# Matmuls planned as units, and samples and meta tokens of the first pooling handled behind its second block

### Which function is being tuned?

```python
def multiscale_pool_mix(xn, prev, w_pool, scale):
    ext = jnp.concatenate([prev.astype(xn.dtype), xn], axis=1).astype(jnp.float32)
    cs = jnp.concatenate([jnp.zeros((b, 1, D_MODEL), jnp.float32), jnp.cumsum(ext, axis=1)], axis=1)
    end = p + jnp.arange(t) + 1
    for g, w in enumerate(POOL_WINDOWS):      # 2, 4, 8, 16
        start = jnp.maximum(end - w, 0)
        ...
        groups.append(s / cnt[None, :, None])
    diff = (pooled - xn...)
    mixed = jnp.einsum('btgc,gcd->btgd', diff, w_pool).reshape(b, t, D_MODEL)
    return mixed * scale, ext[:, -POOL_BUF:].astype(xn.dtype)

def trunk(h, pos, pool_prev, ret_prev, chunked):
    for i in range(DEPTH):                    # pooling in layer 0, retention in layer 1
        xn = rmsnorm(h, norm_mix[i])
        ...
        h = h + mix
        h = h + swiglu(rmsnorm(h, norm_ffn[i]), w_ffn_gate[i], w_ffn_up[i], w_ffn_down[i])
```

### What does the change do?

Matmuls that belong together are held back and recorded as one operation of the planner: pairs and threes in the chunks of retention, fours in the projections and in the transposes of the gate. Their instructions then stand next to each other on TensorE, the waits of all stand ahead of the first, and one signal follows the last. In the first pooling the columns of samples and meta tokens are taken out of block 0's output; their output is made by `p0_late`, after block 1, and the sample sums (`p0_sample`) are recorded there too. The loads at the start are put in another order, and two of them (the second part of the constants, the copy of earlier rows) come behind the pooling.

```diff
+        held = []
+
+        def pe_hold(fn, reads, writes, cost, go):
+
+            assert not held or held[0][2] == writes
+            held.append((fn, reads, writes, cost))
+            if not go:
+                return
+            parts = list(held)
+            del held[:]
+
+            def run(h):
+                ins = None
+                for p in parts:
+                    ins = p[0](h)
+                return ins
+            rd = []
+            for p in parts:
+                rd.extend(k for k in p[1] if k not in rd)
+            P.op('pe', run, reads=rd, writes=writes, cost=sum(p[3] for p in parts))
+
+        def mm(out, lhsT, rhs, start, stop, reads, writes, unit=1, more=False):
             passes = 4 if rhs.dtype == F32 else 1
-            return P.op('pe', lambda h: h.matmul(out, lhsT=lhsT, rhs=rhs, start=start, stop=stop), reads=reads, writes=writes,
-                        cost=passes * max(_free(out), 64) / 2.4 + 1.3)
-
-        def tr(out, in_, ident, reads, writes):
-            return P.op('pe', lambda h: h.transpose(out, in_, ident), reads=reads, writes=writes, cost=max(_free(out), 64) / 2.4 + 1.3)
+            pe_hold(lambda h: h.matmul(out, lhsT=lhsT, rhs=rhs, start=start, stop=stop), reads, writes,
+                    passes * max(_free(out), 64) / 2.4 + 1.3, (stop and not more) or len(held) == unit - 1)
+
+        def tr(out, in_, ident, reads, writes, unit=1):
+            pe_hold(lambda h: h.transpose(out, in_, ident), reads, writes, max(_free(out), 64) / 2.4 + 1.3,
+                    len(held) == unit - 1)
...
         xl = [load_x(A, FIRST[0][0], *FIRST[0])]
-        pvl = P.dma('sp', [(PV[:, 0, :], sp_prev[0:128, :]), (PV[0:112, 1, :], sp_prev[128:240, :])], writes=pvk, semkey='pv')
         xl.append(load_x(A, FIRST[1][0], *FIRST[1]))
-        xl.extend([load_x(A, c0, c0, n, after=xl[0:1]) for (c0, n) in FIRST[2:]])
-        gate.update({1: xl[1:2], 2: xl[2:3], 3: xl[3:4], 4: xl[3:4]})
+        xl.append(load_x(A, FIRST[2][0], *FIRST[2], after=xl[0:1]))
+        pvl = P.dma('sp', [(PV[:, 0, :], sp_prev[0:128, :]), (PV[0:112, 1, :], sp_prev[128:240, :])], writes=pvk, semkey='pv',
+                    after=xl[1:2])
+        xl.append(load_x(A, FIRST[3][0], *FIRST[3], after=xl[2:3]))
+        gate.update({1: [pvl], 2: xl[3:4], 3: [1], 4: [2]})
         w_issue()
-        cf2l = P.dma('sp', [(cf[:, NCF1:NCF], cfd[:, NCF1:NCF])], writes=['cf2'], after=xl[3:4])
-        P.dma('sp', [(nps_prev[:, :, :], sp_prev.rearrange("(b j) d -> b j d", j=15)[:, 1:15, :])],
-              semkey='o_npsprev', is_out=True, after=[cf2l])
...
-            pw[b] = rms_stats(c0, n)
+            pw[b] = rms_stats(c0, n, buf=(accB[0], 'accb') if b == 2 else None)
...
         def p0_sample():
-            nrows(xs[:], ['xs'], 0, 0)
...
+        def p0_late(wp, wk):
+
+            pb, pk = PO.take()
+            for cm in range(8):
+                g, m = cm // 2, cm % 2
+                for kc in range(2):
+                    mm(pb[:, cm * 32:(cm + 1) * 32], wp[:, g, kc, m * 128:(m + 1) * 128], B.b(2 * g + kc, 1, 0, 32), kc == 0, kc == 1,
+                       wk + B.bk(2 * g + kc, 1, 0, 32), [pk])
+            tmp = aff[:].rearrange("p a b -> p (a b)")[:, 0:256].rearrange("p (c n) -> p c n", c=8)
+            ak = [k for c in range(8) for k in A.fk(c, 0, 32)]
+            h32 = A.f3()[:, 0:8, 0:32]
+            tt('dve', tmp, pb[:, 0:256].rearrange("p (c n) -> p c n", c=8), bc_n(cf[:, C_PS:C_PS + 8], 32), ALU.mult,
+               [pk, 'cf'], ['aff'])
+            PO.free()
+            tt('dve', h32, h32, tmp, ALU.add, ak + ['aff'], ak)
+            aact(xn[:, 0:8, 0:32], h32, ACT.Square, ak, [k for c in range(8) for k in xk(c, 0, 32)])
+
         def p0_out(b, g, wp, wk):
             c0, n = FIRST[b]
+            if b == 0:
+                c0, n = 32, n - 32
...
                         mm(pg[:, 0:n], wv[:, k, fc * 128:(fc + 1) * 128], xn[:, k, c0:c0 + n], k == 0, k == 7,
-                           wk + xk(k, c0, n), [pgk])
+                           wk + xk(k, c0, n), [pgk], 4)
...
-                            mm(psU[:, c, :], kd[:, c * 128:(c + 1) * 128], va, True, True, kdk + vk, PU)
+                            mm(psU[:, c, :], kd[:, c * 128:(c + 1) * 128], va, True, True, kdk + vk, PU, 2, c == 0)
...
         p0_norm(0)
+        nrows(xs[:], ['xs'], 0, 0)
         p0_meta()
+        p0_norm(1)
+        p0_block(0)
+        p0_norm(2)
+        p0_block(1)
+        p0_norm(3)
         p0_sample()
-        for b in range(last + 1):
-            if b < last:
-                p0_norm(b + 1)
-            else:
-                nrows(halo[:], [('halo', c) for c in range(8)], 1040, last)
-            p0_block(b)
-            if b < last:
-                p0_f(b)
-            else:
-                norm_soon(A, C_NF0, b, FIRST[b][0], FIRST[b][1], 'F00')
+        p0_late(wp, wk)
+        p0_f(0)
+        p0_f(1)
+        p0_block(2)
+        nrows(halo[:], [('halo', c) for c in range(8)], 1040, last)
+        p0_block(3)
+        p0_f(2)
+        norm_soon(A, C_NF0, last, FIRST[last][0], FIRST[last][1], 'F00')
         wrel(wprec)
-        P.dma('sp', [(cs[:, 0, :], csd[0, :, 0:NA]), (cs[:, 1, :], csd[1, :, 0:NA])], writes=csk, semkey='cs')
+        csl = P.dma('sp', [(cs[:, 0, :], csd[0, :, 0:NA]), (cs[:, 1, :], csd[1, :, 0:NA])], writes=csk, semkey='cs')
+        cf2l = P.dma('sp', [(cf[:, NCF1:NCF], cfd[:, NCF1:NCF])], writes=['cf2'], after=[csl])
+        P.dma('sp', [(nps_prev[:, :, :], sp_prev.rearrange("(b j) d -> b j d", j=15)[:, 1:15, :])],
+              semkey='o_npsprev', is_out=True, after=[cf2l])
```

More of the change, by code:

```diff
@@ L717, in act @@
             return P.op('act', fn, reads=reads, writes=writes, cost=cost)
-        def mm(out, lhsT, rhs, start, stop, reads, writes):
-            passes = 4 if rhs.dtype == F32 else 1
-            return P.op('pe', lambda h: h.matmul(out, lhsT=lhsT, rhs=rhs, start=start, stop=stop), reads=reads, writes=writes,
-                        cost=passes * max(_free(out), 64) / 2.4 + 1.3)
-        def tr(out, in_, ident, reads, writes):
-            return P.op('pe', lambda h: h.transpose(out, in_, ident), reads=reads, writes=writes, cost=max(_free(out), 64) / 2.4 + 1.3)
+        held = []
[16 more added lines that the diff above has]
+        def mm(out, lhsT, rhs, start, stop, reads, writes, unit=1, more=False):
+            passes = 4 if rhs.dtype == F32 else 1
+            pe_hold(lambda h: h.matmul(out, lhsT=lhsT, rhs=rhs, start=start, stop=stop), reads, writes,
[3 more added lines that the diff above has]
+                    len(held) == unit - 1)
         def tt(eng, out, a, b, op, reads, writes):
@@ L805, in square, with rms_root @@
             return o, ok
-        def rms_root(pb, pk, n):
-            r, rk = rstdR.next()
+        def rms_root(pb, pk, n, buf=None):
+            r, rk = buf if buf else rstdR.next()
             first = aact(r[:, 0:n], pb[:, 0:n], ACT.Ln, [pk, 'epsb'], [rk], bias=epsb[:, 0:1])
@@ L830, in last_sum, with rms_stats @@
             tt('pool', out, x[0], x[1], ALU.add, x[2], outk)
-        def rms_stats(c0, n, tiles=range(8)):
+        def rms_stats(c0, n, tiles=range(8), buf=None):
             bank = SX
@@ L836, in rms_stats @@
                 mm(pb[:, 0:n], onesb[:], xn[:, c, c0:c0 + n], c == tiles[0], c == tiles[-1], ['onesb'] + xk(c, c0, n), [pk])
-            out = rms_root(pb, pk, n)
+            out = rms_root(pb, pk, n, buf)
             bank.free()
@@ L1097, in go @@
                             mm(pb[:, 0:n], wp[:, g, kc, m * 128:(m + 1) * 128], dfb[:, kc, 0:n], kc == 0, kc == 1,
-                               wk + [('dfb', kc)], [pk])
+                               wk + [('dfb', kc)], [pk], 2)
                         hadd(B, cm, c0, n, pb, pk, cf[:, C_PS + cm:C_PS + cm + 1])
@@ L1130, in go @@
                         mm(pg[:, 0:n], wv[:, k, fc * 128:(fc + 1) * 128], xn[:, k, c0:c0 + n], k == 0, k == 7,
-                           wk + xk(k, c0, n), [pgk])
+                           wk + xk(k, c0, n), [pgk], 4)
                     for k in range(8):
                         mm(pu[:, 0:n], wv[:, k, 256 + fc * 128:256 + (fc + 1) * 128], xn[:, k, c0:c0 + n], k == 0, k == 7,
-                           wk + xk(k, c0, n), [puk])
+                           wk + xk(k, c0, n), [puk], 4)
                     sg, sgk = sgR.next()
@@ L1149, in go @@
                         mm(pb[:, 0:n], wv[:, kc, mmi * 128:(mmi + 1) * 128], C.b(hc, hs, c0, n), kc == 0, kc == nk - 1,
-                           wk + C.bk(hc, hs, c0, n), [pk])
+                           wk + C.bk(hc, hs, c0, n), [pk], 4)
                     hadd(T, m, c0, n, pb, pk)
@@ L1248, in gn_gate @@
             for e4 in range(4):
-                tr(pv[:, e4, 0:n], on[0:n, e4 * 128:(e4 + 1) * 128], identb[0:n, 0:n], [onk, 'identb'], [pgk])
+                tr(pv[:, e4, 0:n], on[0:n, e4 * 128:(e4 + 1) * 128], identb[0:n, 0:n], [onk, 'identb'], [pgk], 4)
```

(22 more changed lines are left out.)

### What did one profiled run look like?

The page is one execution under the profiler, slowest core; times in us unless marked ns, Lnnn a source line. Parts: engine busy times, 40 slices in busy tenths (PEclk is TensorE's granted clock), DMA queues, the critical chain, the costliest instruction groups (busy, mean ns, idle before and its releaser), DMA issues.

```text
span 1644.7 us, 32433 instructions; the slowest of 8 cores (1629.8 to 1644.7 us)
## 1 busy us (share of the span) xinstructions
PE 1581.0 (96%) x10775; PEld 1002.9 (61%) x10775; DVE 885.0 (54%) x1650; ACT 665.3 (40%) x1174; POOL 610.2 (37%) x921
## 2 busy tenths in 40 slices
PE   5899999999999998999999999999999999999996
PEld 4666666555565555666666666665555655666665
DVE  4822222855656782888374444576567657422225
ACT  5511022354433763444374535465454445220124
POOL 5300002557847671222140111134588578000014
PEclk9999999999999999999999999999999999999998
DMA  8544344243236568475769998967533331544413
GB/s 211 107 70 86 68 75 77 52 78 65 51 66 142 106 179 211 103 180 148 169 163 222 219 246 222 222 177 216 152 73 78 78 65 27 116 78 79 80 35 105
DMA packets 55746, 201.30 MB, mean 122 GB/s; under 512 B 6688, under 2 KB 21024, under 8 KB 45840
## 3 DMA queue, kind: packets, MB, share of 16 engines
q0 software_dynamic: 15840, 103.82, 37.4%
q1 hardware_dynamic: 39600, 95.07, 17.1%
q10 hardware_dynamic: 144, 0.35, 0.1%
HBM read 256.69 MB, written 47.25 MB: 185 GB/s over the span
## 4 chain that ended last, share of the span: by engine, by line
PE 85%; DMA 5%; DVE 3%; POOL 2%; issue 2%; ACT 1%; DVEq 0%; SPq 0%; POOLq 0%; ACTq 0%
PE pb L721 77%; PE po L721 3%; DMA nrs<-U 2%; DMA U<-sret 2%; PE psU L721 2%; PE sx L721 2%; PE sx L725 1%; DMA hC<-sp_prev 1%; PE psU L1299 1%; POOL accb L730 0%; DVE U L733 0%; DVE hB L733 0%; PE po L1337 0%; POOL aff L730 0%; ACT L741 0%
## 5 line engine op out<-in xcount | busy, mean ns | idle before, releaser
L721 PE MATMUL pb<-xn,wring 128*128 128x352 bf16 (+3 forms) x5856 | 914.8, 308 | 14.5 <-DVE hC L730 7.9
L721 PEld LDWEIGHTS pb<-xn,wring 128*128 128x128 bf16 x5856 | 562.4, 98 | 308.1 <-issue 28.3
L721 PE MATMUL pb<-hC,wring 128*128 128x352 bf16 (+4 forms) x2576 | 411.3, 305 | 2.1 <-DVE hB L730 1.9
L730 DVE TENSOR_TENSOR hC<-pb,sg 128x352 bf16<-128x352 f32 (+3 forms) x270 | 136.3, 508 | 352.1 <-PE pb L721 341.9
L721 PEld LDWEIGHTS pb<-hC,wring 128*128 128x128 bf16 x2576 | 245.7, 98 | 123.6 <-issue 8.9
L741 ACT ACTIVATE sg<-pb 128x352 bf16<-128x352 f32 (+3 forms) x270 | 120.6, 451 | 471.7 <-PE pb L721 454.8
L721 PE MATMUL pb<-wring,xn 128*128 128x512 bf16 (+1 forms) x544 | 155.1, 379 | 0.0
L157 POOL DMA_DIRECT2D wring<-w_gu x44 | 24.6, 560 | 313.3 <-PE pb L721 311.3
L730 POOL TENSOR_TENSOR accb<-accb,sq 128x352 f32<-128x352 f32 (+2 forms) x108 | 94.4, 874 | 81.1 <-ACT sq L741 57.4
L730 DVE TENSOR_TENSOR hB<-pb,hB 128x352 f32<-128x352 f32 (+4 forms) x152 | 73.3, 494 | 81.2 <-PE pb L721 79.1
L730 DVE TENSOR_TENSOR hA<-pb,hA 128x352 f32<-128x352 f32 (+1 forms) x144 | 72.4, 512 | 68.8 <-PE pb L721 68.3
(11 more groups left out here) (155 smaller groups left out, 1680.1 us busy)
## 6 DMA issues: line engine op xcount, KB each, us to landing
wring<-w_gu POOLq DMA_DIRECT2D x44, 1024.0 KB, 10.5
U<-sret SPq DMA_DIRECT2D x60, 512.0 KB, 6.5
nrs<-U SPq DMA_DIRECT2D x60, 512.0 KB, 9.0
wring<-w_in POOLq DMA_DIRECT2D x24, 1024.0 KB, 10.5
wring<-w_d POOLq DMA_DIRECT2D x16, 768.0 KB, 9.0
wring<-w_d POOLq DMA_DIRECT2D x16, 640.0 KB, 11.1
wring<-w_out POOLq DMA_DIRECT2D x8, 1024.0 KB, 10.0
hA<-xT SPq DMA_DIRECT2D x2, 1408.0 KB, 14.8
```

What stands on the lines that cost most here:

```text
L721: return P.op('pe', lambda h: h.matmul(out, lhsT=lhsT, rhs=rhs, start=start, stop=stop), reads=reads, writes=writes, cost=passes * max(_fr ...
L730: return P.op(eng, lambda h: h.tensor_tensor(out=out, in0=a, in1=b, op=op), reads=reads, writes=writes, cost=cost)
```

### How fast was the old version?

| what | before |
| --- | --- |
| median of 3 runs (lowest, highest) | 1647.43 us (1644.41, 1648.02) |
| the profiled execution: its own time, its span | 1646.35 us, 1644.7 us |
| spans of the 8 cores | 1629.8 to 1644.7 us |
| TensorE matmul (PE), busy | 1581.0 us, 96% |
| VectorE (DVE), busy | 885.0 us, 54% |
| ScalarE (ACT), busy | 665.3 us, 40% |
| GpSimd (POOL), busy | 610.2 us, 37% |
| matmuls | 10775 |

### What was expected?

Head bound by VectorE's late-starting work, with TensorE waiting and DMA the second limit; steady projections by fully busy TensorE. Sum: 1647.4 - 7 (head) - 2 (grouping) = 1638.4 us; predicted 1638.5 us, between 1628 and 1648.

### Did it help?

New time over old: 0.993, so faster.

The kernel takes 1635.91 us (median; 1632.74 us the fastest) against 1647.43 us before: ratio 0.993, 95% interval 0.9918 to 0.9943. The gain is clear of the measurement, 11.5 us by the medians.

What follows compares the result with a forecast made beforehand.

Steps and rivals of the forecast that it cites:

- 7 us of the 11 reach the end: Head: first block needs no wait of 4.8 us nor 6.98 us of sample matmuls; 7 us of some 11 gained.
- The share of the DMA: Head: DMA is the second limit, share near 1 from 30 to 60 us; two transfers leave this stretch.
- I give that 2 us: Steady projections: TensorE is always busy, so grouping alters only order and signals; 2 us gained, with much doubt.
- The strongest way to the other side: Retention: short chains wait up to three matmuls, 0.45 us, at some 30 steps; 13 us lost, 1653 us; slower's chance 0.13.

### Why was the prediction right, and where it was not?

The prediction was right in direction and nearly in size: 1638.5 us forecast, 1635.9 us measured, from 1647.4 us. Its parts were not. It gave 7 us to the new head (the first 85 us, where samples and meta tokens now come behind the second block of the pooling) and 2 us to the grouping of matmuls. Alone, the grouping was worth 0.43%, some 7 us; the new head added about 0.27% to it, some 4.4 us, an estimate from two ratios taken on two chips. One term was too large and one too small, so it is luck that the sum came so near.

**Main cause.** It is the grouping. With the grouping alone, the old head kept, the kernel took 0.9957 of the time before (0.9938 to 0.9975); with the new head alone, matmuls single, it took 1.0058 (1.0036 to 1.0081), slower, and most of that loss lies behind the first SwiGLU network ("first network" below): 1379.4 us from its end on the mean core, against 1365.8 before. The four measured kernels with grouped matmuls, three orders of instructions under two heads, lie at 0.993 to 0.9957; the three orders with single matmuls lie at 1 to 1.0104. They do not overlap, but three orders against three are few: a mere draw of the planner is unlikely, not excluded. The gain goes with short waits: of each time from one matmul's start to the next one's behind the head, what is over the columns at 2.4 GHz, where that is under 0.9 us. Their sum was 36 to 49 us with single matmuls and 28 to 34 us with groups, on every core whose records are complete. Putting all signals back under the very same order left them at 30.2 us on the mean and the ratio at 0.9947, so fewer signals are not the cause that the traces show. That leaves the order that the planner makes as the likely way. Two things were not separated from it: the waits of a group, which stood ahead of its first matmul in every run with groups, and what in the planner makes the difference, half as many operations to order or that no group can be cut into.

**The head: "7 us of the 11 reach the end".** This term was too large, and its reason failed. The prediction took TensorE's wait of 4.8 us for the samples' earlier rows and the 6.98 us of their 32 small matmuls, 11 us in all, for what kept VectorE idle, and expected VectorE's work to move forward. The first stencil did start earlier, at 16.5 us instead of 23.0 us (mean of the cores). Then another wait took over: TensorE runs in its queue's order, and the sums of the third block (block 2) stand ahead of the first block's projections; their input landed at 22.9 us on the slowest core. VectorE's work up to 35 us, the third engine in these windows (core 7 before, then core 4 after; busy us and instructions of PE, PEld, DVE, ACT, POOL; PEclk, DMA share, GB/s), was 13.6 us before and 12.5 us after:

```profile
0.00:35.00 35.00, 18.04 (x127) 15.45 (x128) 13.62 (x36) 15.24 (x52) 18.95 (x49) 1.00 0.82 206
...
0.00:35.00 35.00, 15.10 (x125) 12.47 (x126) 12.48 (x34) 16.55 (x53) 19.01 (x50) 1.00 0.75 186
```

On the mean of the eight cores it was 14.6 and 14.0 us: it did not move forward at all. The share of the DMA did fall as forecast (1.20 to 0.87 at 35 to 40 us, 1.03 to 0.52 at 50 to 55 us). The parts of the new head (late samples, order of the loads, the two transfers moved) were run only together, so what each is worth is not shown. What came through is 3.2 us at the end of the first network (270.0 to 266.8 us on the mean core); in the two other kernels with groups and the new head (all signals back; another seed) it ended at 268.6 and 269.3 us, 1.4 and 0.7 us ahead of before. TensorE's timeline of the changed kernel's core 7 (start us, us, operation, [idle before]) shows the steps:

```profile
12.24 1.33 PE L742 MATMUL sx<-xn,onesb 128*128 128x176 bf16 x8 [12.24 <-ACT xn L763]
...
16.25 0.40 PE L742 MATMUL pb<-hB,snb 128*128 128x144 bf16 x2 [0.36 <-DVE hB L755]
...
20.70 0.84 PE L742 MATMUL sx<-xn,onesb 128*128 128x352 bf16 x2 [2.09 <-ACT xn L763]
...
26.18 1.23 PE L742 MATMUL po<-cf_sb,hC 112*128 112x16 f32 x10
```

The stencil (pb<-hB,snb) begins at 16.25 us, and at 20.70 us the sums of block 2 (352 columns) come after a wait. The last row is the second thing seen: ten of the samples' matmuls in 1.23 us, 0.12 us each, where before 32 took 6.98 us, 0.22 us each. The prediction had not counted this. It is TensorE's clock and not the move as such: with the new head and single matmuls, core 2 ran the same ten at a granted clock of 0.50 (first line: its timeline; second: its window, as above):

```profile
28.91 2.25 PE L740 MATMUL po<-cf_sb,hC 112*128 112x16 f32 x10
...
27.40:36.90 9.50, 9.50 (x53) 8.93 (x53) 2.79 (x10) 3.95 (x13) 3.12 (x8) 0.50 0.72 168
```

In the profiled execution of the change the clock had risen by 28.0 us on all eight cores. With another seed it rose only at 41 us on two cores, with all signals back only at 33 to 41 us on three, and in both kernels these cores ended the first network 3.5 us later than the others; so a part of the 3.2 us may be this. With single matmuls the new head gained nothing there: 273.1 us and, the same program again, 272.2 us, and still 271.1 us on the ten of those sixteen cores where the clock was up when the samples' matmuls ran. So its gain in the head is seen only with the groups.

**The grouping: "I give that 2 us".** Mis-sized, some 7 us measured, by its reason: it looked at the steady stretch, where there is nothing to gain. There 1209 matmuls take 180.00 us both before and after; from start to start they are 149.2 ns apart, 2.5 ns over 352 columns at 2.4 GHz. The Trainium skill ("TensorE: Matmul & The Clock Gate", Back-to-back issue gap) gives columns at 2.4 GHz plus 2.5 ns for a lone matmul at full clock; the stretch of this trace agrees. What the groups changed lies behind it, where retention and sample updates are woven into the projections: alone they brought the mean core from 1365.8 to 1360.4 us behind the first network.

**The slowest core.** The metric counts it, and from before to the change it gained 7.7 us behind the first network, where the mean core gained 2.9 us. Waits of over 0.9 us did not become less as a whole (12.4 us on a core before and after, on the mean of those with complete records); on the slowest core the longest fell from 6.7 to 2.5 us. Before, its one long wait was in the second network. VectorE's timeline on core 7, kernel before, and below it TensorE's (start us, us, operation, [idle before]):

```profile
635.90 0.53 DVE L730 TENSOR_TENSOR hC<-pb,sg 128x352 bf16<-128x352 f32 x1 [2.25 <-PE pb L721]
644.99 1.61 DVE L733 SCALAR_TENSOR_TENSOR U<-psU,ksf,U 128x512 f32<-128x512 f32 x2 [8.57 <-DMA U<-sret]
646.52 0.91 DVE L730 TENSOR_TENSOR hC<-pb,sg 128x352 bf16<-128x352 f32 x2
```

```profile
632.69 7.80 PE L721 MATMUL pb<-xn,wring 128*128 128x352 bf16 x52 [1.50 <-ACT sg L741]
647.18 3.09 PE L721 MATMUL pb<-xn,wring 128*128 128x352 bf16 x10 [6.68 <-DVE hC L730]
```

VectorE has the update of a sample's state next in its queue and waits 8.57 us for the state to land; the product hC that would free TensorE's bank stands behind it, so TensorE waits 6.68 us. Meanwhile its granted clock falls to the lower level (windows as above):

```profile
645.50:652.00 6.50, 4.82 (x17) 2.49 (x18) 2.35 (x5) 0.46 (x1) 0.00 (x0) 0.50 0.99 299
652.50:660.00 7.50, 7.50 (x53) 5.05 (x52) 1.54 (x3) 1.37 (x3) 0.53 (x1) 1.00 0.55 105
```

The 17 matmuls behind the wait are 293 ns apart instead of 149, 2.5 us more in all, so the wait cost this core some 9 us. Cores 0, 3, 5 and 6 had no such wait and ended by 1631.8 us at the latest. In the changed kernel VectorE's longest wait for a state on the slowest core was 4.9 us. Whether the order or the landing of the transfers set this core by core was not isolated.

**"The strongest way to the other side"** had the sign wrong. It let groups of four hold up the short chains of retention at a cost of 13 us. No run shows that; all of them with groups have less of the short waits.

**Luck.** With another seed of the planner's random tries the kernel before took 1.0104 of its time, the change 0.9934 of the same kernel before. So part of how small the gain looks is that the order before was the better one of the two that were tried for it.

Two cores of the change with the other seed show what is left between cores:

```profile
core 0: 1637.7 us, clock 0.995
core 4: 1623.4 us, clock 0.996
```

One program, 14.3 us between two cores. On core 0 the clock rose at 41.6 us and on core 4 at 25.2 us, and the first network ended at 272.2 and 267.0 us: 5.2 of the 14.3 us.

### What carries over to other kernels?

Where a planner orders the instructions, change its seed on both sides before crediting a change: here a seed alone was worth 1.04%, more than the change. Record what belongs together as one operation, and judge orders on the chip: the planner's estimate put an order 1.2 us ahead that took 17 us longer. A wait that is taken out of the head is worth what the next one lets through, so ask what lands next and what stands in the same queue ahead of the work that was freed.

### What was not expected of the hardware?

The windows of the kernel before print a granted clock of 1.00 for the first 25 us, and TensorE does not run at it there. The samples' f32 matmuls took 0.22 us each at 17 to 24 us, and 0.12 us each in the changed kernel at 26 us. The first eight sums of 176 columns took 1.33 us, 166 ns each, and from start to start most are 147 ns apart: that is 1.2 GHz (147 ns) and not 2.4 GHz (73 ns). The trace says why: its first entry for the granted clock comes at 27.6 us on core 7 before (25.8 us on core 7 after), and the windows count as 1.00 what has no entry. At that entry the pace changes: matmuls of 144 columns go from 120 ns to 63 ns from start to start. So the pace of the matmuls, and not the 1.00 of the early rows, tells the clock there.

With a signal on each matmul and with one for each group of four, dense matmuls of 352 columns kept a pace of 149 ns.
